# Sample products from unsplit output weights ahead of attention, the first full tile inside its last turns, and a ring of ten weight places

### What does this kernel compute?

```python
qp, kp, vp, bp, up = _mix_in(_rmsnorm(hp, norm_mix), w_in)        # 1024 x 3072 projection
attn_p = _combine([_branch_prompt(qp, kp, vp, d) for d in (1, 4, 16)])   # 8 heads x 64, windows of 128 keys
attn_s = _combine([_branch_sample(qs, kk, vv, d, w_buf) for d in (1, 4, 16)])
conv_p, conv_s = ...                                              # short convolution of 3 taps, 512 channels

def _mix_out(attn, conv, g_a, g_c, w_out):                        # the output projection
    o = concat([_rmsnorm(attn, g_a), _rmsnorm(conv, g_c)])        # 512 + 512
    return o @ w_out                                              # 1024 x 1024
hp = hp + _mix_out(attn_p, bp * conv_p, ...)
hs = hs + _mix_out(attn_s, bs * conv_s, ...)

tok = _rmsnorm(concat([hp, hs]), norm_ffn)                        # 1032 rows
f = _moe(tok, ...)   # top 1 of 4 groups, top 2 of its 8 experts; gate and up 1024 x 512, down 512 x 1024
y = _rmsnorm(concat([hp, hs]) + f, norm_final)
```

### Which lines change?

It does three things.

- The sample tile's products (`project_sample`) are computed from w_out rows loaded unsplit, with the gain multiplied into the sample's 8 columns (`gain_sample`) in place of the weights. Two of their four parts run within the last tile of the in-projection, two in attention's turn 1. The sums are copied out of PSUM (`hold_sample`) and back in at the end of attention (`bring_sample`). w_out is thus loaded twice, and the loads for the split wait until the sample products have used the unsplit rows.
- Three of the four groups of the first full tile (p = 1) run in attention's last three turns, the fourth behind it. The sample's root moves into an attention turn too. The transposes and router products of the sample tile move behind them.
- The expert ring gets a tenth place at offset 210784, of 16384 bytes. It ends beyond the old END (212832), so the memory kept for descriptors of dynamic DMAs is set to 2048 bytes, and small routing tables move. Load 8 now waits for the last normed rows and router sums, load 9 for what load 8 waited for.

```diff
+        TENTH = 210784
...
+        s_gained = pack("sample_gained", [KD, NS])
+        wo_row = [at("wo_row0", MISC + 12416, [D])] + [at(f"wo_row{i}", MISC + 16544 + 4096 * (i % 3), [D])
+                                                       for i in (1, 2, 3)]
+        s_held = at("sample_held", SROW, [512])
...
-        RING = (0, 6, 7, 2, 4, 1, 3, 5, 8)
-        ring = [at(f"expert_w{i}", unit(u), [2 * HALF]) for i, u in enumerate(RING)]
+        RING = (0, 6, 7, 2, 4, 1, 3, 5, None, 8)
+        ring = [at(f"expert_w{i}", TENTH if u is None else unit(u), [2 * HALF]) for i, u in enumerate(RING)]
...
-        PROJECT_AT = NSTEP - 1
         FREE_BANKS_FROM = LAST_FAR
-
-        first_groups = [(0, 1), (1, 1), (0, 0), (1, 0)]
-        SAMPLE_BANK = 1
...
+        ROOT_AT = NSTEP - 2
+
+        group_order = [[(0, 1), (1, 1), (0, 0), (1, 0)], [(0, 1), (0, 0), (1, 1), (1, 0)]]
+        group_order += [[(0, 0), (0, 1), (1, 0), (1, 1)]] * (NT - 2)
+        SAMPLE_BANK, SAMPLE_BACK = 7, 5
...
+            def load_wo_rows(j):
+
+                for c in range(2):
+                    slot = (2 * j + c) % 4
+                    k = c * MA + j
+                    if slot == 3 and j == 1:
+                        sp.wait_ge(sample_turned, 3)
+                    sp.dma_start(wo_row[slot], a["w_out"][k * P:(k + 1) * P, :]).then_inc(wo_in[slot], 16)
+
+            wait_emptied(sp, number["vn", MA - 1, 2])
+            sp.wait_ge(blocks_turned, 2 * MA)
+            sp.wait_ge(spv_used, NS)
+            load_wo_rows(0)
+            load_wo_rows(1)
+            sp.wait_ge(sample_projected, 1)
+            load_wo_rows(2)
+            sp.wait_ge(sample_projected, 2)
+            load_wo_rows(3)
...
             for k in range(KD):
+                if k == 0:
+                    sp.wait_ge(sample_projected, 3)
+                if k == 2:
+                    sp.wait_ge(o_ready, 4)
                 if k >= 4:
                     sp.wait_ge(wo_ready, k - 3)
                 sp.dma_start(wo_raw[k % 4], a["w_out"][k * P:(k + 1) * P, :]).then_inc(wo_in[k % 4], 16)
...
             for i in (5, 6, 7):
                 load_weights(i)
+            sp.wait_ge(lg_used, NT)
+            sp.wait_ge(h2_ready, NT)
+            load_weights(8)
             sp.wait_ge(first.xT_ready, 2)
             sp.wait_ge(gates_ready, 1)
             sp.wait_ge(h2_out[0], 16 * 5)
-            load_weights(8)
+            load_weights(9)
...
+            def project_sample(j):
+
+                pe.wait_ge(s_attn, 4 if j == MA - 1 else 3)
+                for c in range(2):
+                    pe.wait_ge(wo_in[(2 * j + c) % 4], 16 * (j // 2) + 16)
+                for g, (half, c) in enumerate(group_order[0]):
+                    ins = mm(sample_out(g), s_gained[:, c * MA + j, :],
+                             wo_row[(2 * j + c) % 4][:, half * 512:(half + 1) * 512], start=(j == 0), stop=(j == MA - 1),
+                             skip_group_check=True)
+                if j < MA - 1:
+                    ins.then_inc(sample_projected, 1)
+                else:
+                    ins.then_inc(o_ready, 4)
...
                 proj(g)
+                if (kind, i, n) == tiles[-1] + (1,):
+                    project_sample(0)
+                    project_sample(1)
...
-            def project_sample(n):
-
-                for w in (wo_hi, wo_lo):
-                    for g, (half, c) in enumerate(first_groups):
-                        m = c * MA + n
-                        ins = mm(sample_out(g), (qT, cT)[c][:, n, SEQ:NTOK], w[:, half, m, :].bitcast(F32),
-                                 start=(n == 0 and w is wo_hi), stop=(n == MA - 1 and w is wo_lo),
-                                 skip_group_check=True)
-                        if n == MA - 1 and w is wo_lo:
-                            ins.then_inc(o_ready, 1)
...
             for n in range(NSTEP + 3):
                 if 2 <= n < NSTEP + 2:
                     turn_probs(n - 2)
+                if n == 1:
+                    project_sample(2)
+                    project_sample(3)
                 if n < NSTEP:
                     scores(n)
-                if n == PROJECT_AT:
+                if n == ROOT_AT:
+                    pe.wait_ge(masked, 4 * FREE_BANKS_FROM)
+                    square_sums(0)
+                if n == NSTEP:
                     pe.wait_ge(wo_ready, KD)
-                    pe.wait_ge(masked, 4 * FREE_BANKS_FROM)
-                if n >= PROJECT_AT:
-                    project_sample(n - PROJECT_AT)
+                    pe.wait_ge(a_ready, 1)
+                if n >= NSTEP:
+                    for k in range(MA):
+                        project(1, *group_order[1][n - NSTEP], k)
                 if n >= 3:
                     spread_sums(n - 3)
                     weigh_values(n - 3)
...
-            square_sums(0)
-            for p in range(1, NT):
+            square_sums(1)
+            for n in range(MA):
+                project(1, *group_order[1][3], n)
+            for pair in range(4):
+                turn_pair(0, pair)
+            for p in range(2, NT):
                 pe.wait_ge(a_ready, p)
                 for n in range(MA):
                     project(p, 0, 0, n)
+                    if p == 2 and n % 2 == 1:
+                        route_pair(0, n - 1)
+                        route_pair(0, n)
...
+            def hold_sample():
+
+                act.wait_ge(o_ready, 4)
+                act.wait_ge(q_out, 16)
+                act.wait_ge(scored, NS + 1)
+                nc.scalar.copy(s_held, bank(SAMPLE_BANK)).then_inc(sample_held, 1)
+
+            def bring_sample():
+
+                act.wait_ge(sample_held, 1)
+                act.wait_ge(pT_dve, copied["dve"])
+                act.wait_ge(pT_act, copied["act"])
+                nc.scalar.copy(bank(SAMPLE_BACK), s_held).then_inc(sample_held, 1)
...
+                if n == 2:
+                    hold_sample()
+                if n == NSTEP + 2:
+                    bring_sample()
...
+            def gain_sample(k, x, lo, hi):
+
+                vec.tensor_tensor(s_gained[:, k + lo:k + hi, :], x[:, lo:hi, SEQ:NTOK],
+                                  gout[:, k + lo:k + hi].unsqueeze(2).broadcast_to([P, hi - lo, NS]), ALU.mult
+                                  ).then_inc(s_attn, 1)
...
                 for c in branches:
-                    dve.wait_ge(o_ready, used_by(p, half, c))
-                    out = sample_out(first_groups.index((half, c))) if p == 0 else bank(2 * half + c)[0:w, :]
+                    if p == 0:
+                        dve.wait_ge(sample_held, 2)
+                        out = sample_out(group_order[0].index((half, c)), SAMPLE_BACK)
+                    else:
+                        dve.wait_ge(o_ready, used_by(p, half, c))
+                        out = bank(2 * half + c)[0:w, :]
...
-    nc = _bacc.Bacc("TRN2", target_bir_lowering=False, num_devices=1)
+    nc = _bacc.Bacc("TRN2", target_bir_lowering=False, num_devices=1, dynamic_dma_scratch_size=2048)
```

More of the change, by code:

```diff
@@ L266, in program @@
         over = Pack(WEI + 6 * 16384, WEI + 7 * 16384)
[L267 to L270, removed]
         o_mul = over("o_mul", [MORE])
@@ L297, in program @@
         fin_order = [6, 0, 7, 1, 2, 3, 4, 5, 8]
-        r_count = at("r_count", TMP + 16384, [NE])
-        r_exc = at("r_further_start", TMP + 16384 + 4 * NE, [NE])
-        pack = Pack(TMP + 13312, TMP + 16384)
+        pack = Pack(TMP + 12672, TENTH)
+        r_count = pack("r_count", [NE])
+        r_exc = pack("r_further_start", [NE])
         sidx_t = pack("sidx_tail", [NCOL], I32)
@@ L317, in program @@
         r_placed = r_light
-        pack = Pack(TMP, TMP + 13312)
+        listing = Pack(R_IS, R_IS + 4 * (MID // 2) * MID)
+        r_ob, r_inc = (listing(f"re{i}", [NE]) for i in range(2))
+        r_mul = listing("r_mul", [MORE])
+        r_list = listing("r_list", [OVER])
+        pack = Pack(TMP, TMP + 12672)
         xg = pack("x_rows", [D])
@@ L384, in program @@
         sample_turned = sem("sample_turned")
+        sample_projected = sem("sample_projected")
+        sample_held = sem("sample_held")
         sample_copied = sem("sample_copied")
@@ L387, in program @@
         spv_used = sem("spv_used")
-        spv_ready = sem("spv_ready")
         s_attn = sem("s_attn")
@@ L616, in program, with sample_out, sums_out @@
         FIRST_AT = 11
-        PROJECT_AT = NSTEP - 1
         FREE_BANKS_FROM = LAST_FAR
-        first_groups = [(0, 1), (1, 1), (0, 0), (1, 0)]
-        SAMPLE_BANK = 1
-        def sample_out(g):
-            return bank(SAMPLE_BANK)[32 * g:32 * g + NS, :]
+        ROOT_AT = NSTEP - 2
+        group_order = [[(0, 1), (1, 1), (0, 0), (1, 0)], [(0, 1), (0, 0), (1, 1), (1, 0)]]
+        group_order += [[(0, 0), (0, 1), (1, 0), (1, 1)]] * (NT - 2)
+        SAMPLE_BANK, SAMPLE_BACK = 7, 5
+        def sample_out(g, b=SAMPLE_BANK):
+            return bank(b)[32 * g:32 * g + NS, :]
```

(62 more changed lines are left out.)

### What did one profiled run look like?

The page is one execution under the profiler, slowest core; times in us unless marked ns, Lnnn a source line. Parts: engine busy times, 40 slices in busy tenths (PEclk is TensorE's granted clock), DMA queues, the critical chain, the costliest instruction groups (busy, mean ns, idle before and its releaser), DMA issues.

```text
span 1083.1 us, 19546 instructions
## 1 busy us (share of the span) xinstructions
PE 1051.1 (97%) x8052; PEld 684.3 (63%) x8052; DVE 448.0 (41%) x1100; ACT 272.8 (25%) x594; POOL 130.3 (12%) x167
## 2 busy tenths in 40 slices
PE   7999999999999999999999999999999999997987
PEld 6899999999967767888744433444434444443323
DVE  5414546233167657888864421212211111111156
ACT  7212221110137863323121111111111111111114
POOL 1001211002100000000112111121111112021010
PEclk9999999999999999999999999999999999999999
DMA  8216776234144206113999999999999999999987
GB/s 256 79 39 159 167 189 162 70 119 137 60 137 156 83 28 275 40 78 126 397 369 410 407 419 420 420 418 422 419 418 420 418 419 418 419 418 419 422 341 310
DMA packets 111133, 294.73 MB, mean 272 GB/s; under 512 B 43874, under 2 KB 68602, under 8 KB 86146
## 3 DMA queue, kind: packets, MB, share of 16 engines
q1 hardware_dynamic: 61634, 245.00, 56.9%
q0 software_dynamic: 14960, 40.03, 10.7%
q10 hardware_dynamic: 34448, 8.42, 3.5%
HBM read 276.38 MB, written 32.07 MB: 285 GB/s over the span
## 4 chain that ended last, share of the span: by engine, by line
PE 81%; DMA 7%; SPq 7%; DVE 3%; issue 1%; ACT 1%; DVEq 0%; POOLq 0%; ACTq 0%
PE psum L1292 15%; PE psum L916 9%; PE psum L918 8%; PE psum L917 8%; PE psum L1350 7%; SPq L782 6%; PE psum L1306 5%; PE psum L1050 3%; DMA expert_w<-in_w_up 3%; PE psum L1052 3%; PE psum L1051 3%; PE psum L1333 2%; PE psum L1276 2%; DMA y_tile<-y_rows 2%; PE psum L1001 1%
## 5 line engine op out<-in xcount | busy, mean ns | idle before, releaser
L1292 PE MATMUL psum<-expert_w,xT 128*64 128x512 f32 x512 | 228.9, 600 | 8.3 <-DMA expert_w<-in_w_up 8.1
L1294 PE MATMUL psum<-expert_w,xT 128*64 128x512 f32 x512 | 229.0, 600 | 0.0
L916 PE MATMUL psum<-h_hi,w_hi 128*128 128x344 f32 (+2 forms) x576 | 185.8, 323 | 3.0 <-DVE h_lo L1826 3.0
L918 PE MATMUL psum<-h_hi,w_lo 128*128 128x344 f32 (+2 forms) x576 | 184.0, 319 | 0.0
L917 PE MATMUL psum<-h_lo,w_hi 128*128 128x344 f32 (+2 forms) x576 | 183.9, 319 | 0.0
L1292 PEld LDWEIGHTS psum<-expert_w,xT 128*64 128x64 f32 x512 | 69.1, 138 | 145.6 <-issue 143.1
L1350 PE MATMUL psum<-expert_w,hT 128*64 128x512 f32 x512 | 116.9, 598 | 0.9 <-DVE hT L2425 0.9
L916 PEld LDWEIGHTS psum<-h_hi,w_hi 128*128 128x128 f32 x576 | 108.2, 188 | 5.4 <-DVE h_lo L1826 3.9
L917 PEld LDWEIGHTS psum<-h_lo,w_hi 128*128 128x128 f32 x576 | 108.3, 188 | 0.0
L918 PEld LDWEIGHTS psum<-h_hi,w_lo 128*128 128x128 f32 x576 | 108.2, 188 | 0.0
L2413 DVE TENSOR_TENSOR hid<-psum,silu_gate 64x512 f32<-64x512 f32 x32 | 21.8, 683 | 197.5 <-ACT silu_gate L1665 187.1
(11 more groups left out here) (335 smaller groups left out, 1383.2 us busy)
## 6 DMA issues: line engine op xcount, KB each, us to landing
expert_w<-in_w_gate SPq DMA_DIRECT2D x64, 1024.0 KB, 24.9
expert_w<-in_w_up SPq DMA_DIRECT2D x64, 1024.0 KB, 28.2
expert_w<-in_w_down SPq DMA_DIRECT2D x64, 1024.0 KB, 28.2
w_raw<-in_w_in SPq DMA_DIRECT2D x24, 512.0 KB, 5.3
y_tile<-y_rows SPq DMA_DIRECT2D x16, 512.0 KB, 13.0
kv<-in_cache_k POOLq DMA_DIRECT2D x24, 256.0 KB, 5.1
kv<-in_cache_v POOLq DMA_DIRECT2D x24, 256.0 KB, 4.7
x_tile<-in_x_prompt SPq DMA_DIRECT2D x8, 512.0 KB, 5.4
```

The costliest lines, as they stand in the source:

```text
L916: mm(ps, wh[:, k, :], h_hi[:, k, cols], start=(k == 0), stop=False)
L918: ins = mm(ps, wl[:, k, :], h_hi[:, k, cols], start=False, stop=(k == KD - 1))
L1292: mm(bank(0)[0:HEAD, :], xT[:, k, 0:HEAD], up[:, k, :], start=(k == 0), stop=(k == KD - 1), skip_group_check=True)
L1294: ins = mm(bank(0)[HEAD:P, :], xT[:, k, 0:HEAD], gate[:, k, :], start=(k == 0), stop=(k == KD - 1), skip_group_check=True)
```

### How long did it take before?

| what | value |
|---|---|
| median of 3 runs | 1086.1 us (1084.65 to 1086.41) |
| profiled execution: its own time | 1085.33 us |
| profiled execution: span | 1083.1 us |
| TensorE matmuls (PE) busy | 1051.1 us, 97% |
| TensorE weight loads (PEld) busy | 684.3 us, 63% |
| VectorE (DVE) busy | 448.0 us, 41% |
| ScalarE (ACT) busy | 272.8 us, 25% |
| GpSimd (POOL) busy | 130.3 us, 12% |
| moved by DMA | 294.73 MB, mean 272 GB/s |
| last chain by engine | PE 81%, DMA 7%, SyncE's queue 7%, DVE 3% |

### What was expected?

The weight stream was taken to bound the kernel from about 550 us, its start hanging on TensorE's output projection. Ring 2.2 us plus projection 2 us gave 4.2 us, so 1086.1 - 4.2 = 1081.9 us, predicted as 1082, range 1077 to 1087.

### What happened to the run time?

Change in run time: +0.31%.

The changed kernel takes 1089.98 us (median of 7 runs, 1088.89 to 1090.54) against 1086.41 us of the kernel before (7 runs in the same rounds). The ratio is 1.0031, 95% interval 1.002 to 1.0042: it is slower by 0.31%, some 3.4 us. Beside the runs of a later experiment the same kernel gave 1.0032 (1.002 to 1.0043). Its profiled execution has a span of 1087.5 us, 4.4 us longer than that of before.

A forecast was written before the change was run, and what follows sets the result against it.

The forecast's parts named there:

- the hole in the weight stream closes: Weight stream, 550 to 555 us: a tenth ring place lets one more load out, closing a 2.2 us gap.
- the stream's shift is the end's shift: Weight stream, from about 550 us on: it bounds the kernel, so whatever brings it forward brings the end forward; no size.
- half of the sample's products are saved, 3.7 us, and the other 3.7 us paid earlier: Output projection: unsplit rows leave half of the sample products' 7.3 us; the remaining 3.7 us is paid before and inside attention.
- 5 us of waiting leave the joint: Output projection, 406.85 to 411.85 us: the wait on a ScalarE root and four VectorE residual sums goes, 5 us removed.
- a new wait takes back only a part: Before the second full tile: VectorE's eight residual pieces of 0.76 us delay bank reuse; part of this offsets the gain.
- the net of 2 us: Output projection: 5 us removed, against 3.7 us paid earlier and part of a new wait, put at about 2 us.
- the rival: Attention: split w_out loads wait for sample products, ScalarE stalls, stretching it some 6 us to 1088.5 us; chance of slower 0.12.

### Why was the prediction wrong?

The main cause of the measured loss is a serial chain of VectorE and ScalarE work that begins when attention ends and that the second full tile of the output projection has to wait for. The change put three of the four groups of products that covered this chain ahead of its beginning. They pushed the beginning back by 4.4 us and left the chain bare: TensorE waited 8.7 us in one piece at a joint where it had waited 1.9 us. With these groups alone put back behind attention the kernel took 1084.93 us in place of 1090.6; with the groups left in place and the chain reordered it took 1084.31 us. So the forecast of a gain of 4.2 us, to 1082 us, met a loss of 3.4 us.

**That the hole in the weight stream closes (forecast 2.2 us): right.** The DMA share from 550 to 555 us rose from 0.56 to 1.02. The ring of ten places alone made the kernel before faster by 0.46%, 5.0 us, and taking the tenth place from the changed kernel made it slower by another 0.22% (1093.25 us, ratio 1.0054). The first figure is larger than the hole. In the two traces 1.3 us of it are the clock of TensorE behind its wait at attention's end, which fell to half in the execution before and not in that with the ring alone; the rest stays open.

**That the stream's shift is the end's shift: right.** The second weight load came 5.67 us later, less 2.2 us of hole 3.5 us, against a measured 3.4 us. In the six profiled executions with ten places the end of the span lies 571.6 to 572.8 us behind this load, early or late; before, it was 573.4 us. By the two spans the hole was 1.3 us and the loss 4.4 us, so that the close agreement of the first sum is partly luck.

**That half of the sample's products are saved, 3.7 us, and the other 3.7 us paid earlier: right in the sizes, but without the effect.** The two earlier batches took 1.83 us each and attention's first sums came 3.85 us later. In the changed kernel the saving in the last turns did not show, since the first full tile's groups took the freed place and more: about 8.7 us in three turns, where the sample's products had taken 7.3 us in four. It did not show without them either: with these groups back behind attention, its last values still came at 406.70 us against 405.76 before, since TensorE waited 4.1 us in the last turns. Two table loads of ScalarE (1.28 us each), brought there by the sample's root, stand in the chain ahead of these waits; no run took them out. So with the ring and the sample's part alone the kernel took 1084.93 us (ratio 0.9983), with the ring alone 1083.07 us (0.9954): the sample's part did not gain, it cost 0.29%. By the two traces the weight stream started only 0.9 us later; what lies between the two figures stays open.

**That 5 us of waiting leave the joint: this is the step that failed.** The 5 us were read from the chain, as the distance from the sample's root (406.85 us) to the next product (411.85 us). A chain names what released what; it doesn't say that the engine at its end stood idle meanwhile. TensorE was at work on the first full tile's first group until 409.4 us and on four small sums until 409.9, and waited 1.94 us. So less than 2 us could be had there. Nor did the root leave the joint for nothing: its table load was gone from the start of the chain, but the sample's norm, which needs a root too, now had to load the table itself. From attention's last values to the sample's residual sums it took 2.59 us in place of 2.95, and the wait for the norm's root grew from 1.61 to 2.89 us.

**That a new wait takes back only a part: mis-sized.** As written the sum doesn't come out: 5 us less 3.7 us leaves 1.3 us before anything is taken off for the new wait, not the net of 2 us, and 1.3 us would have made the forecast 1082.6 us. The wait was named, with the eight residual sums of 0.76 us, but the chain was not followed to its start. From attention's last values (411.08 us) to the second full tile (425.91 us) are 14.8 us: the sample's residual, its norm with a load of ScalarE's function table (1.28 us), the next tile's squares, sums and split, two more residual sums. With the groups put back behind attention the same stretch measured 14.9 us (406.70 to 421.64 us). It didn't change with the place of the products, so it is the length that products must cover here. Before, VectorE had its part done 13.9 us behind attention's last values, but four groups, the sample's transposes and its router products stood in front of the second tile and it started without this wait; in the changed kernel one group of 2.6 us and the transposes did. Taking the squares, sums and split out of this chain cut the wait to 5.67 us, and taking the residual sums ahead of the sample's norm as well brought the second full tile to 420.70 us.

**That attention itself would stretch by ScalarE's waits for w_out (the rival, 1088.5 us): near in its time, wrong in its cause.** In the changed kernel's trace no such wait is on the chain. In the run with the squares taken ahead ScalarE did wait 1.4 us for these rows, so the rival's mechanism exists here, at a fraction of its forecast 6 us.

The clock is no main cause. After the idle stretch TensorE was granted 0.50, and the second tile's first group, with the sample's router products now between its parts, took 6.1 us (425.91 to 431.98) where it had taken 3.1 us (423.89 to 426.98). But in the kernel before products at half the clock (0.43 us from one to the next in place of 0.23) stood behind its shorter wait as well, in the first full tile, and the reordered kernel became 6.7 us faster with the clock still at 0.50 from 420 to 425 us. With the groups back behind attention the clock stayed at 1.00; six products at the full clock make some 1.2 us, by estimate from the two spacings, of what that run gained in its trace.

In sum, by ratios to the kernel before: the ring -0.46%, the sample's products ahead and its root in a turn +0.29%, the first full tile into the last turns +0.49%, together +0.32%.

### What carries over to other kernels?

Work of TensorE that stands behind a stage may be the cover for a serial chain on other engines: before moving it forward, measure the chain from the stage's last output to the next tile's first product, and count what is left in front of that product. A stretch between two entries of the chain of waits is no idle time; the idle time is in the engine's own order, beside what ended it. Where cover has to go, shorten the chain first: here two changes of order on VectorE and ScalarE were worth 0.62%. And price each part of a change by itself: by its median no run with the sample's products ahead of attention was faster than the tenth weight place alone (1083.07 us).

### What did the runs show of the hardware?

With 2048 bytes for the descriptors of dynamic DMAs GpSimd's transfers were no slower: with the ring of ten places as the only change the gathers of expert rows landed in 8.2 us (median of 28) against 8.3 before, and the stores of expert outputs in 6.9 us as before.

The root of the sample, taken into attention's turns, brought table loads of ScalarE with it: 1.28 us each at 397.31, 399.39 and 417.96 us in the changed kernel, where the same stretch before had a single one, at 406.85 us. The Trainium skill, page "ScalarE: Activation LUTs", section "What ACT_TABLE_LOAD costs", gives about 1283 ns for a load at every switch to another set of functions; the trace agrees, with 1.28 us, and shows the switch to the square root and back. The last of the three stands in the chain at the joint. With the first full tile's groups put back behind attention, the first two, at 397.11 and 399.19 us there, stand in the chain through attention's last turns.

A wait of about 2 us did not always cost TensorE its clock: behind 1.94 us it was granted 0.50 in the kernel before (0.43 us from one product to the next), behind 1.99 us it kept 1.00 with the ring of ten as the only change (0.23 us).
